# Moving the index computation, a cache copy and one gather step in a hybrid decoder step

**Profiler page.** The page is one execution under the profiler, slowest core; times in us unless marked ns, Lnnn a source line. Parts: engine busy times, 40 slices in busy tenths (PEclk is TensorE's granted clock), DMA queues, the critical chain, the costliest instruction groups (busy, mean ns, idle before and its releaser), DMA issues.

```text
span 1473.9 us, 29400 instructions
## 1 busy us (share of the span) xinstructions
PE 1373.1 (93%) x11340; PEld 932.1 (63%) x11340; DVE 932.9 (63%) x1592; ACT 668.5 (45%) x1499; POOL 604.8 (41%) x554
## 2 busy tenths in 40 slices
PE   7999997887999869997998999999999999999996
PEld 4545553544444436564444888888888888888885
DVE  5787886785778736666478566666666665333333
ACT  6433325655667636664444444444444444321122
POOL 3234434794677621101474344433344431360523
PEclk9999997978999999998999999999999999999998
DMA  9357556000000075774332123333222227996733
GB/s 369 134 193 253 193 179 224 17 1 1 1 1 1 2 288 231 286 262 116 107 115 87 42 75 87 87 87 87 81 69 66 73 83 187 303 260 193 210 141 122
DMA packets 142712, 195.82 MB, mean 133 GB/s; under 512 B 5163, under 2 KB 121359, under 8 KB 139975
## 3 DMA queue, kind: packets, MB, share of 16 engines
q1 hardware_dynamic: 131039, 127.36, 28.4%
q0 software_dynamic: 11520, 67.11, 12.2%
q10 hardware_dynamic: 56, 0.01, 0.0%
HBM read 168.12 MB, written 30.75 MB: 135 GB/s over the span
## 4 chain that ended last, share of the span: by engine, by line
PE 34%; DVE 12%; issue 6%; ACT 5%; DMA 4%; POOL 2%; DVEq 1%; SPq 1%; ACTq 0%; POOLq 0%
PE psum L1971 24%; DVE arena L2398 3%; DMA arena<-in_w_gate 2%; DMA arena<-in_cache_kv_sel,sel_idx 2%; PE psum L1948 2%; PE psum L1220 2%; PE psum L1232 2%; DVE arena L2441 2%; ACT arena L2158 1%; DVE arena L2472 1%; PE psum L1258 1%; DVE arena L2447 1%; ACT arena L2212 1%; PE psum L1280 1%; ACT arena L2196 1%
## 5 line engine op out<-in xcount | busy, mean ns | idle before, releaser
L1971 PE MATMUL psum<-arena 128*128 128x272 f16 x5544 | 647.5, 279 | 7.9 <-DVE arena L2392 5.1
L1971 PEld LDWEIGHTS psum<-arena 128*128 128x128 f16 x5544 | 537.4, 97 | 116.6 <-DVE arena L2392 5.4
L2398 DVE SCALAR_TENSOR_TENSOR arena<-arena 128x512 f16<-128x512 f32 x154 | 139.8, 938 | 124.4 <-ACT arena L2158 124.4
L2909 PE MATMUL psum<-arena 128*128 128x512 f16 (+1 forms) x768 | 150.9, 354 | 0.0
L1130 POOL TENSOR_TENSOR arena<-arena 128x768 f32<-128x768 f32 (+3 forms) x96 | 131.4, 1383 | 5.0
L2665 POOL DMA_INDIRECT arena<-in_cache_kv_cmp,cmp_idx x64 | 78.8, 1231 | 132.3 <-PE psum L2934 96.9
L999 ACT ACTIVATE arena<-psum,arena 128x384 f32<-128x384 f32 (+3 forms) x192 | 104.6, 552 | 53.5 <-DVE arena L1043 23.1
L2909 PEld LDWEIGHTS psum<-arena 128*128 128x128 f16 x768 | 74.0, 97 | 71.8 <-issue 2.9
L1948 PE MATMUL psum<-arena 128*128 128x512 f16 (+1 forms) x432 | 96.6, 383 | 4.1 <-DVE arena L2343 4.1
L943 PE MATMUL psum<-arena 128*128 128x128 f32 x528 | 90.0, 295 | 9.4 <-POOL arena L1130 9.3
L2529 DVE SCALAR_TENSOR_TENSOR arena<-arena 128x1408 f16<-128x1408 f32 x28 | 57.0, 2040 | 62.1 <-ACT arena L2295 62.1
(11 more groups left out here) (309 smaller groups left out, 1929.5 us busy)
## 6 DMA issues: line engine op xcount, KB each, us to landing
arena<-in_w_down SPq DMA_DIRECT2D x40, 704.0 KB, 8.6
ops_dram<-arena SPq DMA_DIRECT2D x44, 272.0 KB, 2.6
arena<-ops_dram SPq DMA_DIRECT2D x4, 2992.0 KB, 11.1
arena<-in_w_gate SPq DMA_DIRECT2D x22, 512.0 KB, 5.2
arena<-in_w_up SPq DMA_DIRECT2D x22, 512.0 KB, 6.6
arena<-in_x_prompt SPq DMA_DIRECT2D x16, 512.0 KB, 4.4
arena<-in_w_in SPq DMA_DIRECT2D x8, 908.0 KB, 11.9
arena<-in_cache_kv_win SPq DMA_DIRECT2D x8, 512.0 KB, 3.3
```

The source lines that it names most:

```text
L1971: ins = pe.matmul(out[:, 0:TC], w[wp][:, k, :], x[xp][:, k, c * TC:(c + 1) * TC], start=(first and k == 0 and i == 0), stop=(k == n_k - 1 ...
L2398: nc.vector.scalar_tensor_tensor(slots[w][name][1], raw_q[name], WS, slots[w][name][0], ALU.mult, ALU.subtract).then_inc(w_low, 1)
L2909: ins = pe.matmul(dst[:, 0:n], hT[s][xp][:, k, :], w_in[wp][:, k, c0:c0 + n], start=(k == 0 and i == 0), stop=(k == KD - 1 and i == 2))
```

**Old kernel.**

- median of three runs: 1472.91 us (1470.8 to 1475.66)
- the profiled execution, its own time: 1475.66 us
- its span in the profile: 1473.9 us
- PE busy: 1373.1 us, 93%
- DVE busy: 932.9 us, 63%
- ACT busy: 668.5 us, 45%
- POOL busy: 604.8 us, 41%
- DMA traffic in the first fortieth of the span (37 us): 369 GB/s
- mean DMA traffic: 133 GB/s

**Reference program.**

```python
h = rms_norm(x, g_pre_mix)
q, kv_c, kv_s, kv_w, gates, u = project(h, pos, w_in)     # h @ w_in, rotary on q, kv_s, kv_w
# sample group, per sequence, pt = page_table[b]:
past_c = cache_kv_cmp[pt].reshape(past, 2, KV_HEADS, HEAD_DIM)
summ = einsum('...nlcgd,lcd->...ncgd', blocks_of_32(past_c), cmp_pos)   # weighted block sums
...
new_win = concatenate([cache_kv_win, kv_w], axis=1)[:, -512:]           # output kv_win_sample
pool_state = concatenate([state_pool, u], axis=1)[:, -15:]              # output pool_sample
# then compressed, selected and window attention, pooling, output projection, SwiGLU FFN
```

**Patch.** Three things move. (1) The small matmuls that spread the page table now run before the first tile's turn, in PSUM bank 0 behind the transpose of the gains, and one semaphore increment covers both; VectorE's index arithmetic, which stood between the first and second weight splits, now follows the copy of the gain columns, and the reciprocal of the first tile's norm comes after it instead of before that copy. (2) The two copies from input to output (window cache and pooling state) are issued right after the weight loads instead of after the projection. (3) In the last round `gather(t - 1, 7)` follows the saving of the keys' low half, as in the other rounds.

```diff
@@ -2607,6 +2607,13 @@
                     sp.wait_ge(in_split, k - IN_SLOTS + 1)
                 sp.dma_start(raw_in[k % IN_SLOTS], w_in_v[:, k, :]).then_inc(weight_loaded[k], 16)
 
+            new_win = a["cache_kv_win"].rearrange("l b w k g d -> (l b) w (k g d)")
+            win_out = out["kv_win_sample"].rearrange("l b w k g d -> (l b) w (k g d)")
+            sp.dma_start(win_out[:, 0:WIN - ST, :], new_win[:, ST:WIN, :]).then_inc(stored, 16)
+            pool_out = out["pool_sample"].rearrange("l b h c -> (l b) h c")
+            pool_in = a["state_pool"].rearrange("l b h c -> (l b) h c")
+            sp.dma_start(pool_out[:, 0:HIST - ST, :], pool_in[:, ST:HIST, :]).then_inc(stored, 16)
+            n_stored[0] += 2
 
             def tile_io(t, s, load):
 
@@ -2625,13 +2632,6 @@
             tile_io(7, 1, None)
             tile_io(8, 0, None)
             setup_sp(sp)
-            new_win = a["cache_kv_win"].rearrange("l b w k g d -> (l b) w (k g d)")
-            win_out = out["kv_win_sample"].rearrange("l b w k g d -> (l b) w (k g d)")
-            sp.dma_start(win_out[:, 0:WIN - ST, :], new_win[:, ST:WIN, :]).then_inc(stored, 16)
-            pool_out = out["pool_sample"].rearrange("l b h c -> (l b) h c")
-            pool_in = a["state_pool"].rearrange("l b h c -> (l b) h c")
-            sp.dma_start(pool_out[:, 0:HIST - ST, :], pool_in[:, ST:HIST, :]).then_inc(stored, 16)
-            n_stored[0] += 2
 
             sp.wait_ge(z_saved, TILES + 1)
             for name, c0 in (("kv_cmp", 0), ("kv_sel", KVR)):
@@ -2762,10 +2762,6 @@
         @block.vector
         def _(dve):
             step = Chain(dve, dve_step)
-            def invert(t, s):
-                dve.wait_ge(x_std, t + 1)
-                nc.vector.reciprocal(x_stat[:, 2 + s:3 + s], x_stat[:, 2 + s:3 + s]).then_inc(x_inv, 1)
-
             step(nc.vector.memset(cmp_idx[:], 0))
             step(nc.vector.memset(sel_idx[:], 0))
             nc.vector.memset(uT[:, :, 0:HIST], 0.0).then_inc(edge_cleared, 1)
@@ -2776,10 +2772,24 @@
                 pages = pt_rows.rearrange("b (j q) -> b j q", j=4)[:, :, 4 * e:4 * e + 4]
                 ins = nc.vector.tensor_copy(pt_rep8[:, e].rearrange("b j (q n) -> b j q n", q=4), pages.unsqueeze(3).broadcast_to([SB, 4, 4, 32]))
             ins.then_inc(pt_spread, 1)
-            invert(0, 0)
             dve.wait_ge(cols_turned, 1)
             step(nc.vector.tensor_copy(arena[:, cols_at:cols_at + NCOLS], bank(0)[:, 0:NCOLS]))
             nc.vector.tensor_scalar(g_ws, g_cols[:, 0, :], WS, None, ALU.mult).then_inc(g_scaled, 1)
+            step(nc.vector.tensor_copy(pt_f[:], bank(0)[:, 32:32 + SB]))
+
+            step(nc.vector.scalar_tensor_tensor(
+                idx_f[:], bank(0)[:, 40:40 + SB * NCH].rearrange("p (c b) -> p b c", c=NCH), float(PAGE // CL),
+                const("cmp_off").unsqueeze(1).broadcast_to([P, SB, NCH]), ALU.mult, ALU.add))
+            nc.vector.tensor_copy(cmp_idx[:, 0:SB * NCH], idx_f[:].rearrange("p b c -> p (b c)")).then_inc(idx_ready, 2)
+            dve.wait_ge(idx_ready, 2)
+            step(nc.vector.scalar_tensor_tensor(
+                idx_f[:, :, 0:2], pt_f[:].unsqueeze(2).broadcast_to([P, SB, 2]), float(2 * PAGE // LC),
+                const("sel_off").unsqueeze(1).broadcast_to([P, SB, 2]), ALU.mult, ALU.add))
+            nc.vector.tensor_copy(sel_idx[:, 0:2 * SB].rearrange("p (b c) -> p b c", b=SB), idx_f[:, :, 0:2]).then_inc(idx_ready, 2)
+
+            def invert(t, s):
+                dve.wait_ge(x_std, t + 1)
+                nc.vector.reciprocal(x_stat[:, 2 + s:3 + s], x_stat[:, 2 + s:3 + s]).then_inc(x_inv, 1)
 
             def low(t, s):
                 dve.wait_ge(xT_done, t + 1)
@@ -2850,36 +2860,20 @@
                 if t:
                     gather(t - 1, 5)
                     gather(t - 1, 6)
-                if t == NT:
-                    gather(t - 1, 7)
                 if t < NT:
                     dve.wait_ge(q_high, t + 1)
                     nc.vector.scalar_tensor_tensor(qT_half[:, NT - 1 - t, 1, :, :], qT_ps, SCALE, qT_half[:, NT - 1 - t, 0, :, :],
                                                    ALU.mult, ALU.subtract).then_inc(qT_saved, 1)
                 dve.wait_ge(k_high, t + 1)
                 nc.vector.tensor_tensor(kT_half[:, 1, :, t, :], kT_ps[:, 0:2, :], kT_half[:, 0, :, t, :], ALU.subtract).then_inc(kT_saved, 1)
-                if t and t < NT:
+                if t:
                     gather(t - 1, 7)
 
-            def indices():
-                dve.wait_ge(cols_turned, 2)
-                step(nc.vector.tensor_copy(pt_f[:], bank(7)[:, 32:32 + SB]))
-
-                step(nc.vector.scalar_tensor_tensor(
-                    idx_f[:], bank(7)[:, 40:40 + SB * NCH].rearrange("p (c b) -> p b c", c=NCH), float(PAGE // CL),
-                    const("cmp_off").unsqueeze(1).broadcast_to([P, SB, NCH]), ALU.mult, ALU.add))
-                nc.vector.tensor_copy(cmp_idx[:, 0:SB * NCH], idx_f[:].rearrange("p b c -> p (b c)")).then_inc(idx_ready, 2)
-                dve.wait_ge(idx_ready, 2)
-                step(nc.vector.scalar_tensor_tensor(
-                    idx_f[:, :, 0:2], pt_f[:].unsqueeze(2).broadcast_to([P, SB, 2]), float(2 * PAGE // LC),
-                    const("sel_off").unsqueeze(1).broadcast_to([P, SB, 2]), ALU.mult, ALU.add))
-                nc.vector.tensor_copy(sel_idx[:, 0:2 * SB].rearrange("p (b c) -> p b c", b=SB), idx_f[:, :, 0:2]).then_inc(idx_ready, 2)
-
+            invert(0, 0)
             dve.wait_ge(g_scaled, 1)
             for k in range(KD):
                 if k == 1:
                     low(0, 0)
-                    indices()
                 if k == 4:
                     invert(1, 1)
                 dve.wait_ge(in_high, k + 1)
@@ -2971,13 +2965,13 @@
 
             pe.wait_ge(const_loaded, 16)
             pe.wait_ge(rows_loaded, 48)
-            pe.transpose(bank(0)[:, 0:NCOLS], col_rows, ident[0:NCOLS, 0:NCOLS]).then_inc(cols_turned, 1)
+            pe.transpose(bank(0)[:, 0:NCOLS], col_rows, ident[0:NCOLS, 0:NCOLS])
+            pe.wait_ge(pt_spread, 1)
+            pe.matmul(bank(0)[:, 32:32 + SB], pt_rep, ident[0:SB, 0:SB], start=True, stop=True)
+            for i in range(NCH):
+                ins = pe.matmul(bank(0)[:, 40 + i * SB:40 + (i + 1) * SB], pt_rep8[:, i // 4, i % 4, :], ident[0:SB, 0:SB], start=True, stop=True)
+            ins.then_inc(cols_turned, 1)
             turn(0, 0)
-            pe.wait_ge(pt_spread, 1)
-            pe.matmul(bank(7)[:, 32:32 + SB], pt_rep, ident[0:SB, 0:SB], start=True, stop=True)
-            for i in range(NCH):
-                ins = pe.matmul(bank(7)[:, 40 + i * SB:40 + (i + 1) * SB], pt_rep8[:, i // 4, i % 4, :], ident[0:SB, 0:SB], start=True, stop=True)
-            ins.then_inc(cols_turned, 1)
             for t in range(NT):
                 tile(t, t % 2, True)
             tile(NT, 0, False)
```

**Forecast.** It took the start before TensorE's first projection and the hand-over to attention to count, with TensorE gapless between. 4.4 (start) + 3.4 (third tile's transfer) + 1.9 (hand-over) = 9.7 us slower, about 1482 us; range 1476 to 1488.

**Effect.** The kernel now needs 1.1% more time.

| | before | after |
|---|---|---|
| median | 1472.95 us (4 runs, 1470.8 to 1475.66) | 1489.1 us (4 runs, 1484.05 to 1490.39) |
| the profiled execution, own time / span | 1475.66 / 1473.9 us | 1487.56 / 1485.8 us |
| PE / DVE busy | 1373.1 / 932.9 us | 1378.1 / 933.9 us |

The change makes the kernel 1.08% slower: ratio 1.0108, 95% interval 1.0087 to 1.013, that is about 16 us (13 to 19). The work is the same, 11340 matmul records in both; TensorE is busy 5 us longer, at a mean granted clock of 0.967 for 0.970.

The account below looks back on a forecast made before the run.

Parts of the forecast that it names:

- the three places: Start before the first projection 4.4 us, third tile held up behind the window copy 3.4, hand-over to attention 1.9.
- the copies' old place: At about 229 us, removing the copy frees transfers that nothing on the path waits for: 0.
- first two terms: Later first projection, 4.4 us, and third tile's load queued behind the window copy, 3.4 us.
- First projection: Start: index matmuls and index arithmetic ahead of the first normalisation; projection near 18.5 instead of 14.05, 4.4 us.
- The prediction's premise: Between the start and the hand-over TensorE works without a gap, so what the start loses stays lost.
- The third tile: Projection: its load queues behind the window copy, holding back ScalarE, then the tile's turn, by an estimated 3.4 us.
- The arrival itself: Third tile expected near 50 us, where ScalarE wants it at about 42; window copy priced at 11 us.
- Hand-over: Projection to attention: last gather product and addition come after the keys' low half, block sums about 1.9 us later.

**Why the change made the kernel slower, and where the prediction was right or wrong.**

**The main cause.** The window copy, 4.1 MB from input to output, was issued on SyncE's queue ahead of the load of the third token tile. It took 21 us, its packets running from 26.0 to 47.1 us, and half of the tile's packets passed beside them, the other half only after, from 47.1 to 50.3. So the tile's load took 32 us to land (issued at 19.03, the statistics on it at 51.08) instead of 18 (issued at 13.40). ScalarE waited 10.35 us for it, in order, with everything behind it; TensorE idled 5.0 us before that tile's turn and came out of the idle time at a granted clock of 0.50. With nothing but the copies moved in the kernel before, it took 1483.09 us, 1.0069 of the time before (interval 1.0047 to 1.0091; 10.2 us). With nothing but the copies put back in the changed kernel the ratio was 1.0042 instead of 1.0108, and with the copies still issued early, at 18.5 us, but right behind the tile's load, also 1.0042. So what costs is that the copy stands ahead of this load: in that last run VectorE waited 7.08 us for gathered rows and TensorE lost nothing.

The Trainium skill, page "DMA: Bandwidth & Descriptors", section "Queues, rings and completion order", says that each transfer engine takes the descriptors of a queue in ring order; the landing in 11.5 us ahead of the copy and in 32 us behind it agrees.

**Direction and the three places: right.** The prediction named a later first projection, a later third tile and a later last block sum, said that nothing is won where the copies were taken away, and forecast slower. All three were found, and no run shows a gain at the copies' old place. It forecast 9.7 us and 1482 us; measured were 16 us (13 to 19) and 1489.1 us, above its range of 1476 to 1488. The traces put 13.15 us of this at the start of attention: 8.35 up to the third tile's turn, where the forecast's first two terms gave 7.8; about 3.0 from TensorE's lower clock after two waits, for which it had no term; and 1.8 from the later gather step, for which it had 1.9.

**First projection, forecast 4.4 us later: 3.8 measured.** The chain was as forecast: index matmuls from 5.96 to about 10.0 us (nine matmuls, 18 records, which the prediction counts as 17), gain columns copied at 10.00, normalisation at 11.60, projection at 17.86. By the end of the first tile, 3.2 us were left, since fewer of its matmuls ran at the slow rate (the first 72 records took 16.22 us for 16.83). The prediction's premise, that TensorE works without a gap behind the start and what the start loses stays lost, did not hold in the changed kernel: TensorE waits 5.0 us for the third tile, whose arrival hardly depends on when the projection starts. With the index order put back and the copies left early, TensorE waited 9.72 us instead of 5.00, the third tile's turn started at 55.90 us instead of 55.64 and the next block sums at 70.11 instead of 69.14. The sum counts nothing twice by this, since its next term takes only what the tile holds up beyond the start's delay. Alone, on the kernel before, the index order cost 3.2 us (ratio 1.0022, 1.001 to 1.0034).

**The third tile, forecast 3.4 us beyond the start's delay: 7.1 measured, the term that was mis-sized.** The block sums at the end of the projection stand at 229.53 us in the changed kernel and at 222.42 with the copies put back. Of the 7.1 us between them 4.9 are the later turn (55.64 against 50.70), and 2.2 are TensorE at half its clock: the turn took 1.97 us for 1.03 and the 48 matmuls behind it 11.80 for 10.52. The step that failed is that a new wait of TensorE was priced without the slow matmuls behind it. The 4.9 for 3.4 is offset by the start, which had lost 3.4 us at this turn and not 4.4.

The arrival itself, forecast near 50 and measured at 51, was luck. The prediction priced the copy at 11 us, from 4.1 MB at 385 GB/s. The tile had landed at 31.4 us before (issued at 13.40, 18.0 us to landing), so 11 us more give about 42, just when the prediction has ScalarE want it, and no wait. The copy took 21 us, and no number in the prediction leads to the 50.

The Trainium skill, page "TensorE: Matmul & The Clock Gate", section "What's actually happening", says that the default is the throttled state and that activity releases it; the trace agrees, with 0.69 granted from 52 to 55 us, in which TensorE had no work, 0.50 from 55 to 60, and 1.00 after.

**Hand-over, forecast 1.9 us: 2.6 measured.** The way was right: the product that used to fill VectorE's wait for the keys (1.94 us idle now) comes after it, and the last block sums start 1.8 us later, counted from the sums before them. From those sums to the first score matmul it was 4.39 us before and 7.02 after; the three other kernels with the step changed show 6.97 to 7.02, the three with it unchanged 4.42 to 4.92. The rest is again the clock: the last block sums took 1.93 us for 1.07, at a granted clock of 0.50. What this is worth at the end is less certain: with the last gather step alone put back in the changed kernel it took 1486.27 us, ratio 1.0075 (1.0058 to 1.0092) against 1.0108 (1.0087 to 1.013).

**The range.** Its upper bound of 1488 left little room for a slow clock after each new idle stretch. But the terms as measured, 13.15 us, give 1486.1 us and would still lie inside it; what carries the median past 1488 are the last 3 us, and their cause stays open. The other runs make the spread of executions the likelier one: the copies alone cost 10.2 us, and the gather step by difference 3.0 (6.2 with the copies put back, less 3.2 for the index order alone), 13.2 together. The executions of the kernel before lie 4.9 us apart. These are estimates from ratios and don't settle it.

**What to carry to other kernels.**

A bulk transfer without a deadline belongs behind the loads with one: issued one load too soon it cost 10 us here, and issued right behind that load it cost nothing that could be measured. That it was harmless there rests on slack, since it slowed the gathers as well. Delays that end in the same wait do not add: at the block sums that end the projection, the copies alone cost 11.42 us, the index order alone 3.27 and both together 10.52. So before summing two terms ask which of them ends last, and what the shorter one is then worth. And price a new idle stretch of TensorE as the stretch plus the matmuls behind it at the clock to which it has fallen.

**What the hardware showed that was not expected.**

The copy of 8 x 504 rows ran on half of the transfer engines. In the changed kernel it went as 64 packets of 64.5 KB, eight at a time, each taking 2.39 us. It lasted 21 us both there (26.0 to 47.1 us) and at its old place in the kernel before (231.8 to 252.9), not the 11 us that the prediction worked out from 385 GB/s. The Trainium skill, page "DMA: Bandwidth & Descriptors", section "Why a DMA increments its semaphore by 16 and not by 1", says that a transfer is split over the largest number of engines up to 16 that divides its slowest dimension on both sides; by that, the 8 sequences of this copy give 8 engines, and the eight packets at a time agree. A copy cut into 16 parts was not tried.

It slowed the gathers too, though they are on another queue. In the kernel with the copy right behind the tile's load, from 41.4 us on only eight gathered packets of 4 KB went through between one round of eight copy packets and the next, the rounds 2.5 us apart; 400 more followed from 48.4 us. So a queue of its own might not have saved the tile's load; no run shows it.

After an idle stretch of 5 us TensorE's turn and some ten matmuls behind it ran at half rate, and the 48 matmuls took 11.80 us; after 9.7 us of idling they took 12.52, and after 9.9 us 12.36. So in these traces the longer wait also cost more behind it.
